# Front of a hybrid encoder layer rewritten with channels on partitions, key tiles of 512 frames in plain order

**Profiler page.** How to read it: one execution, slowest core, us unless ns; L and a number is a source line. 1 busy time by engine, 2 the same in 40 slices (tenths; PEclk the granted TensorE clock), 3 DMA queues, 4 the chain that set the end, 5 groups by cost and what they waited for, 6 DMA issues and landing times. The chain is left out here.

```text
span 2406.1 us, 39296 instructions; the slowest of 8 cores (2380.0 to 2406.1 us)
## 1 busy us (share of the span) xinstructions
PE 2150.0 (89%) x13711; PEld 1254.6 (52%) x13711; DVE 984.7 (41%) x1959; ACT 797.2 (33%) x2027; POOL 339.5 (14%) x406
## 2 busy tenths in 40 slices
PE   2799999999958889888456989999999999999999
PEld 0344444444424445444244646666666666666666
DVE  1234444434346888888444643333333333200000
ACT  1244545445455667676453331111111111000000
POOL 2000000000012434343213420000000000000000
PEclk9899999999989999999778999999999999999999
DMA  9957656767394554430595963334345553155552
GB/s 182 178 97 132 92 117 117 110 101 116 62 156 91 79 72 62 62 62 19 98 167 128 197 167 71 71 72 74 75 75 99 95 95 71 48 125 127 123 127 63
DMA packets 165968, 245.01 MB, mean 102 GB/s; under 512 B 75600, under 2 KB 127568, under 8 KB 159440
## 3 DMA queue, kind: packets, MB, share of 16 engines
q0 software_dynamic: 83904, 119.55, 31.4%
q1 hardware_dynamic: 81872, 122.95, 23.0%
HBM read 313.95 MB, written 48.05 MB: 150 GB/s over the span
## 5 line engine op out<-in xcount | busy, mean ns | idle before, releaser
L430 PE MATMUL pKV<-reg,hnT 128*128 128x512 bf16 (+1 forms) x2112 | 481.9, 388 | 36.9 <-DMA reg<-w_in 36.9
L430 PEld LDWEIGHTS pKV<-reg,hnT 128*128 128x128 bf16 (+1 forms) x2112 | 208.4, 100 | 282.3 <-issue 58.3
L1112 PE MATMUL pA<-hb,wg 128*128 128x364 bf16 (+1 forms) x2112 | 346.0, 317 | 0.3 <-ACT hb L1159 0.3
L1124 PE MATMUL pC<-hb,wu 128*128 128x364 bf16 (+1 forms) x2112 | 346.0, 317 | 0.0
L1140 PE MATMUL pSS<-reg,mix 128*128 128x364 bf16 (+1 forms) x2112 | 324.6, 317 | 0.0
L1112 PEld LDWEIGHTS pA<-hb,wg 128*128 128x128 bf16 x2112 | 206.3, 98 | 118.5 <-issue 0.6
L1124 PEld LDWEIGHTS pC<-hb,wu 128*128 128x128 bf16 x2112 | 206.6, 98 | 117.8
L1140 PEld LDWEIGHTS pSS<-reg,mix 128*128 128x128 bf16 x2112 | 206.6, 98 | 117.9
L1174 ACT ACTIVATE sg<-tg 128x364 f32<-128x364 f32 x132 | 66.6, 505 | 572.2 <-DVE tg L1218 572.2
L783 PE MATMUL pX<-reg,wc 128*128 128x390 bf16 (+1 forms) x1152 | 230.4, 321 | 17.8 <-DMA wc<-w_in 9.8
L374 DVE SCALAR_TENSOR_TENSOR kbf<-pKV,rk,gkb 128x128 bf16<-128x128 f32 (+1 forms) x264 | 74.3, 344 | 266.3 <-ACT rk L297 266.3
(11 more groups left out here) (138 smaller groups left out, 2227.5 us busy)
## 6 DMA issues: line engine op xcount, KB each, us to landing
xb<-x_ctx SPq DMA_DIRECT2D x32, 1024.0 KB, 9.2
wg<-w_gatec POOLq DMA_DIRECT2D x44, 512.0 KB, 5.0
wu<-w_upc POOLq DMA_DIRECT2D x44, 512.0 KB, 7.2
mix<-w_downc POOLq DMA_DIRECT2D x16, 1408.0 KB, 11.5
wc<-w_in POOLq DMA_DIRECT2D x24, 512.0 KB, 14.9
reg<-x_ownT SPq DMA_DIRECT2D x16, 544.0 KB, 6.5
x_keep<-reg SPq DMA_DIRECT2D x16, 544.0 KB, 6.6
hb<-x_keep SPq DMA_DIRECT2D x16, 544.0 KB, 4.5
```

What stands on the lines that cost most here:

```text
L430: ins = pe.matmul(pKV[use % 4][:R, :], lhsT=lhs(kc), rhs=w[wi][:, kc, :], start=kc == 0, stop=kc == 15)
L1112: ins = pe.matmul(pA[k % 2][:, :n], lhsT=wg[f % 3][:, kc, :], rhs=hb[:, kc, T0:T0 + n], start=kc == 0, stop=kc == 15)
L1124: ins = pe.matmul(pC[k % 2][:, :n], lhsT=wu[f % 3][:, kc, :], rhs=hb[:, kc, T0:T0 + n], start=kc == 0, stop=kc == 15)
```

**Old kernel.**

| profiled execution | |
|---|---|
| its own time | 2407.68 us |
| span, slowest core (all cores) | 2406.1 us (2380.0 to 2406.1) |
| PE busy | 2150.0 us, 89% |
| DVE, ACT, POOL busy | 984.7, 797.2, 339.5 us |
| granted PE clock, mean | 0.965 |

**Task.**

```python
hn = rmsnorm(x, g_norm1)                       # D_MODEL = 2048
q, k, v, gb, gc, hc = split(hn @ w_in)         # six parts of 1024 columns
q = rmsnorm(q per head, g_q); k = rmsnorm(k per head, g_k)   # 8 heads x 128
# stick-breaking attention, strictly causal, keys = cached + new
z = q . k / sqrt(128)
log_1mb = where(mask, log_sigmoid(-z), 0)
after = reverse_cumsum(log_1mb) - log_1mb
o_attn = (exp(log_sigmoid(z) + after) masked) @ v
# short convolution
u = gc * hc
o_conv = gb * (w0*u[t-2] + w1*u[t-1] + w2*u[t])
x = x + concat(rmsnorm(o_attn), rmsnorm(o_conv)) @ w_out
x = x + (silu(h2 @ w_gate) * (h2 @ w_up)) @ w_down      # h2 = rmsnorm(x), D_FF = 5632
```

**Change tried.**

`stage_a` and `stage_mix` become one `stage_front` in one block. x arrives transposed from the host (channels on partitions); its mean square comes from 16 matmuls with a matrix of ones per block of 128 frames, and the factor lies on all partitions. Keys and queries are projected with the weights stationary, so they come out with channels on partitions, and their norm comes from one more matmul with ones. Values keep frames on partitions, with every second frame of 256 as stationary columns (a strided operand). A tile is 512 frames in plain order: 8 key jobs of one head each, then 8 value jobs of 128 frames by 512 columns; queries of all own frames come after tile 8, the sample. hn of the own frames stays in SBUF (`hown`). Weights, cached keys and values are laid out by the host in the order in which they are read. In the attention the queries 512 to 1023 go first for each head, keys and values of a head are held once, in quarters that are reloaded as they come free, and the convolution fills from step 0 with up to 7 matmuls a step. The sample's cached keys come transposed from the host.

```diff
+        jobs = []
+        for t in range(9):
+            jobs += [("K", t, h) for h in range(8)]
+            for half in range(2):
+                if t < 8:
+                    jobs += [("V", t, (half, q, m)) for q in range(2) for m in range(2)]
...
+        jobs += [("Q", ct, h) for h in range(8) for ct in range(3)]
...
+        for a in range(4):
+            for w_ in ("sq", "ss", "r", "h0", "h1"):
+                put(-1, w_, a)
+        for t in range(1, 9):
+            base, step = tile_start[t] - 16, 4
+            for i in range(4 if t < 8 else 1):
+                a = 4 * t + i
+                put(base + step * i - 1, "sq", a)
+                put(base + step * i, "ss", a)
+                put(base + step * i, "r", a)
+                put(base + step * i + step // 4, "h0", a)
+                put(base + step * i + step // 2, "h1", a)
...
-            for s in range(2):
+            for s in (1, 0):
...
-            if it >= 18:
-                fill[it] = min({0: 8, 128: 7, 256: 6, 384: 4}[units[it]['c0']], 1152 - n)
+            fill[it] = min({0: 7, 128: 6, 256: 5, 384: 4}[units[it]['c0']], 1152 - n)
...
+        def a_sp(sp):
+            def load_x(a):
+                if a >= 2:
+                    sp.wait_ge(s_h, a - 1)
...
+            sp.dma_start(out=g1T[:], in_=d["g1T"][:, :]).then_inc(s_c0, 16)
+            load_x(0)
+            load_x(1)
+            for nm, t in consts[1:]:
...
+        def load_kv(sp, h, q):
...
+            if h > 0:
+                s, P = (1, 4 * q) if q >= 2 else (0, 4 * q)
+                sp.wait_ge(s_O, unit_at[h - 1, s, P] + 1)
...
+            def load_keys(c):
+                if c >= 2:
+                    pool.wait_ge(s_S, first_smp + c)
+                pool.dma_start(out=kc[c % 2], in_=d["ckT"][15 - c]).then_inc(s_ck[c % 2], 16)
...
+                if it == first_smp - 24:
+                    load_keys(0)
+                    load_keys(1)
+                    for c in range(5):
+                        load_values(c)
...
+            def sums(a):
+                n = cols(a)
+                pe.wait_ge(s_xq, a + 1)
+                if a >= 1:
+                    pe.wait_ge(s_lx, a)
+                for k in range(16):
+                    ins = pe.matmul(pX1[:, (a % 4) * 128:(a % 4) * 128 + n], lhsT=onesb[:, :], rhs=xsq[:, k, :n], start=k == 0, stop=k == 15)
+                ins.then_inc(s_ss, 1)
+
+            def key_sums(n, w):
+                pe.wait_ge(s_kq, n + 1)
+                if n >= 2:
+                    pe.wait_ge(s_ln, n - 1)
+                pe.matmul(pN[n % 2][:, :w], lhsT=onesb[:, :], rhs=ksq[n % 2][:, :w], start=True, stop=True).then_inc(s_N, 1)
...
+            for J, (kind, t, a) in enumerate(jobs):
+                for what, b in ev.get(J, ()):
+                    if what == "ss":
+                        sums(b)
+                n = no[J]
+                if kind == "K":
+                    if a == 0:
+                        pe.wait_ge(s_h, min(4 * t + 4, NP))
...
+                    for k in range(16):
+                        if k == 8 and pend:
+                            key_sums(*pend.pop(0))
+                        if kind == "K":
+                            ins = pe.matmul(out[:, :w_], lhsT=wk[a][:, k, :], rhs=hT[t % 2][:, k, :w_], start=k == 0, stop=k == 15)
+                        elif kind == "V":
...
+                            lhs = hT[t % 2][:, k, q * 256 + m:q * 256 + m + 255:2] if t < 8 else hT[0][:, k, :64]
+                            ins = pe.matmul(out[:R, :], lhsT=lhs, rhs=wv[half][:, k, :], start=k == 0, stop=k == 15)
...
+                        ins = pe.matmul(pS[b][:, m, c0:512], lhsT=kTh[:, P * 256 + m:P * 256 + m + 255:2],
+                                        rhs=qT[:, h, u['s'] * 512 + c0:(u['s'] + 1) * 512], start=True, stop=not u['mask'])
...
+        def a_act(act):
+            def event(what, a):
+                n = cols(a)
+                if what == "sq":
+                    act.wait_ge(s_x[a % 2], 16 * (a // 2 + 1))
+                    if a >= 1:
+                        act.wait_ge(s_ss, a)
+                    act.activation(out=xsq[:, :, :n], in_=xs[a % 2][:, :, :n], func=AF.Square).then_inc(s_xq, 1)
...
+            for J in range(NJ + 1):
+                for what, a in ev.get(J, ()):
+                    if what == "r":
+                        event(what, a)
+                if pend:
+                    factor(pend.pop(0))
+                if J < NJ:
+                    if jobs[J][0] == "V":
+                        values(J)
+                    else:
+                        squares(J)
+                        pend.append(J)
+                for what, a in ev.get(J, ()):
+                    if what == "sq":
+                        event(what, a)
...
+                for k in range(0, 8) if what == "h0" else range(8, 16):
+                    ins = dve.scalar_tensor_tensor(out=hT[t % 2][:, k, i * 128:i * 128 + n], in0=xs[a % 2][:, k, :n], scalar=g1T[:, k:k + 1],
+                                                   in1=rbx[a % 2][:, :n], op0=ALU.mult, op1=ALU.mult)
```

More of the change, by code:

```diff
@@ L86, in tr @@
[L86 to L104, removed]
@@ new lines, in stage_front @@
+        hown = sb("hown", [128, 16, NCV], BF, es)
+        qT = sb("qT", [128, 8, NOWN], BF, es)
+        knew = sb("knew", [128, 8, 128], BF, es)
+        vnew = sb("vnew", [128, 1024], BF, es)
+        cpT = sb("cpT", [128, 16], F32, es); csT = sb("csT", [128, 16], F32, es)
+        loc = sb("loc", [128, 10496], BF, es)
+        mixf = mix[:, :, :].rearrange("p a b -> p (a b)")
+        mixA, mixC = mix[:, 0:8, :], mix[:, 8:16, :]
+        wk = [regf[:, h * 2048:(h + 1) * 2048].rearrange("p (k n) -> p k n", n=128) for h in range(8)]
@@ new lines, in stage_front @@
+        rbx = [regf[:, 47104 + i * 256:47360 + i * 256].bitcast(F32) for i in range(2)]
+        lnx = [regf[:, 47616:47872].bitcast(F32)]
+        hT = [mixf[:, i * 8192:(i + 1) * 8192].rearrange("p (k t) -> p k t", t=512) for i in range(2)]
+        vst = [loc[:, i * 1024:(i + 1) * 1024].rearrange("p (h m c) -> p h m c", h=4, m=2) for i in range(4)]
+        v32 = [loc[:, 4096 + i * 1024:5120 + i * 1024].bitcast(F32) for i in range(2)]
+        lnk = [loc[:, 6144 + i * 1024:7168 + i * 1024].bitcast(F32) for i in range(2)]
@@ new lines, in stage_front @@
+        rk = [loc[:, 8192 + i * 1024:9216 + i * 1024].bitcast(F32) for i in range(2)]
+        kTh = regf[:, 16384:20480]
+        Vh = regf[:, 20480:24576].rearrange("p (a b) -> p a b", b=256)
+        wc = [regf[:, 24576 + i * 2048:26624 + i * 2048].rearrange("p (k n) -> p k n", n=128) for i in range(4)]
+        kc = [regf[:, i * 2048:(i + 1) * 2048].rearrange("p (h t) -> p h t", t=256) for i in range(2)]
+        vc = [regf[:, 4096 + i * 2048:6144 + i * 2048].rearrange("p (m n) -> p m n", m=2) for i in range(5)]
@@ new lines, in stage_front @@
+        ef = [regf[:, 32768 + i * 1536:34304 + i * 1536].rearrange("p (a b) -> p a b", b=512) for i in range(4)]
+        tt = [regf[:, 38912 + i * 512:39424 + i * 512] for i in range(2)]
+        lg = [regf[:, 39936 + i * 512:40448 + i * 512] for i in range(2)]
+        rr = [regf[:, 40960 + i * 512:41472 + i * 512] for i in range(2)]
+        osq = regf[:, 41984:43008].bitcast(F32)
+        wt = [loc[:, i * 1024:(i + 1) * 1024].rearrange("p (m t) -> p m t", m=2) for i in range(3)]
+        o32 = [loc[:, 3072 + i * 1024:4096 + i * 1024].bitcast(F32) for i in range(2)]
@@ new lines, in stage_front @@
+        c32 = loc[:, 5120:5900].bitcast(F32)
+        u32 = [loc[:, 5900 + i * 780:6680 + i * 780].bitcast(F32) for i in range(2)]
+        t1 = loc[:, 7460:8228].bitcast(F32)
+        oc32 = [loc[:, 8228 + i * 768:8996 + i * 768].bitcast(F32) for i in range(2)]
+        osqc = regf[:, 14336:15104].bitcast(F32)
+        bank = [ps(f"bk{i}", [128, 512], F32, es) for i in range(4)]
+        pS = [ps(f"pS{i}", [128, 2, 512], F32, es) for i in range(2)]
+        pK = [pS[0][:, 0, :], pS[0][:, 1, :], pS[1][:, 0, :]]
@@ new lines, in stage_front @@
+        jobs += [("Q", ct, h) for h in range(8) for ct in range(3)]
+        NJ = len(jobs)
+        no, nk, nv = [], 0, 0
+        for kind, t, a in jobs:
+            if kind == "V":
+                no.append(nv)
+                nv += 1
+            else:
+                no.append(nk)
+                nk += 1
+        at = {job: J for J, job in enumerate(jobs)}
+        k_last = {t: no[at["K", t, 7]] for t in range(9)}
+        v_last = {t: no[at["V", t, (1, 1, 1) if t < 8 else (1, 0, 0)]] for t in range(9)}
@@ new lines, in stage_front, with width, put @@
+        tile_start = {t: at["K", t, 0] for t in range(9)}
+        q_cols = [[(0, 0, 3)], [(384, 3, 3)], [(768, 6, 2), (1024, None, 1)]]
+        q_span = [(0, 384), (384, 384), (768, 320)]
+        def width(J):
+            kind, t, a = jobs[J]
+            return 512 if t < 8 and kind == "K" else 64 if kind == "K" else q_span[t][1]
+        NP = 33
+        ev = {}
```

(244 more changed lines are left out.)

1089 lines of the change are left out of this document (409 added, 680 removed).

**Predicted.** PE was taken to bound the kernel before the attention, with PE and DVE both above 85% busy in it. Terms of +35 - 10 - 18 - 40, about -35 us, took 2408 to 2375 us, range 2315 to 2430.

**Effect.** Slower: a run takes 3.7% more time than it did.

The changed kernel takes 2494.68 us (median of four runs, 2494.11 to 2496.64) against 2407.04 us: a ratio of 1.037, 95% interval 1.035 to 1.039. It is slower, and the forecast was 2375 us. The profiled execution has a span of 2493.4 us, 87.3 us more than the 2406.1 us of before.

What follows compares the result with a forecast made beforehand.

Steps and rivals of the forecast that it cites:

- The stops themselves: Projections: PE stands still for an evacuation and a square, about 3.1 us, for 27 blocks: 85 us lost.
- a stop costs its own length: Projections: each stop was priced at about 3.1 us, 85 us for 27 blocks, with nothing added for matmuls behind it.
- the way to the other side: Projections: repeated stops lower PE's clock and strided weights load slowly, 60 us more: 2435 us; chance of slower 0.14.
- strided stationary operands that load slowly: Projections: strided key and value weights load slowly, costing 60 us together with the lower clock.
- the start: Before the projections: first key matmul near 53 us, where useful work effectively began near 90; 30 us gained.
- The attention: Attention: with the fill spread over all 192 steps, 455 us instead of 473.
- The wait of 10.7 us for the values: Start of the attention: the 10.7 us wait for v_keep goes, counted as -10 in the sum.
- The sample: Sample part: DMA still sets about 5.5 us a step, 95 us instead of 135.
- the wait for cached keys: Sample part: the 41.6 us of waits for ck mostly go, as keys come transposed and values load early.
- the end of the projections: Projections: they end near 705 us, 35 us later than before.
- the net of PE's own work: Projections: transposes of 58 us go, sums of 35 and 19 us replace them; net about nothing.

Runs made afterwards that it cites:

- stops of 1.9 to 2.6 us: Changed kernel with the square cut in two, the first 8 of 16 chunks one job earlier: 2447.31 us, 1.0171 of the kernel before.

**Why the prediction was wrong.**

**The main cause.** The changed kernel is 87 us slower because its attention begins 121 us later, and that is mostly a stop between jobs that recurs for every frame block. ACT (ScalarE) squared a block of 128 frames behind its work on the output of one job (0.60 us behind a key job), and PE (the matmul engine) asked for the square before the next: 28 stops, 86.3 us, and behind 21 of them matmuls at half clock. With the square moved one job earlier and nothing else changed, the attention began at 685.0 us and not at 807.4 (686.8 in the kernel before), and the kernel took 2368 to 2371 us, 125 us less, and was faster than the kernel before by 1.5%.

**The stops themselves were foreseen and rightly sized.** The prediction put 27 of them at 3.1 us, 85 us, from the length of an evacuation and of a square; 28 stops of 86.3 us were measured.

**The step that failed in its mechanism: a stop costs its own length.** The sum held nothing for what a stop leaves behind. Behind a stop of 2.80 us, eight matmuls of 512 columns took 3.57 us and not 1.89, at a granted clock of 0.50. In all it cost 37 us on top of the 86: 123 us went with the stops, and 21 slow stretches of about 1.7 us are 36 us. The prediction had the falling clock only as the way to the other side, together with strided stationary operands that load slowly, at 60 us. The clock's part belonged in the sum; the other part did not come (weight loads of 104 ns for the strided values against 102 for the keys). The Trainium skill, in "TensorE: Matmul & The Clock Gate", Part 1, describes a throttled default state that activity releases, with 1.2 and 2.4 GHz as its two levels. The trace agrees on the levels: 0.50 in the three busy microseconds behind a stop, 1.00 between the stops.

**The step that failed by most: the start, mis-sized by 44 us.** The first key matmul was forecast at 53 us and came at 97.5. The forecast counted the four blocks of x and a head's weights and overlooked that PE first waits for all 14 small constants, 13 of which were now issued behind two 1 MB loads of x, while 8 MB of weights moved. The last of them ended PE's wait at 65.9 us; in the kernel before, DVE had it at 9.1 us. The loads of x had landed by 15.9 us, so it was the weights that the constants waited beside: from 20 to 60 us the weights' queue moved 1255 packets with 6.43 MB and the constants' queue 1257 with 0.47 MB. The Trainium skill, in "DMA: Bandwidth & Descriptors", section on queues, rings and completion order, says that each DMA engine takes the queues it has work for in turn, a packet at a time. The trace agrees: 1255 packets against 1257. With the constants issued first and the weights held back until they had landed, the first key matmul came at 65.7 us and the kernel took 2462.8 us, 32 less; what each half of that edit gives alone was not run. The other 12 us lie with the loads of x: in that run PE waited 14.35 and 15.47 us for the third and the fifth block's squares, the third square itself for its load.

**A wait that was not seen: 15.2 us.** In the sample's key jobs, which are only 64 columns wide, DVE (VectorE) writes keys into four buffers that each wait for their store, and the stores came while query weights were loading (the DMA share was 0.81 from 700 to 740 us). PE then waited 15.2 us. It was there in every variant (11.3 to 16.2 us) and none of them changed its cause.

**The attention was about right.** Forecast were 455 us, measured 446, before 468. The wait of 10.7 us for the values at its start did go.

**The sample was mis-sized by 20 us, and its gain by 27.** Forecast were 95 us to the rear, measured 114.5; the gain was put at 40 us, from 135, but the same stretch of the kernel before measures 127.0, so 12.5 were gained. The forecast took 5.5 us a step and the wait for cached keys as mostly gone, but the same bytes still cross with two buffers of keys: a load took 10.1 us to land (9.3 before), and PE waited 49.3 us for them, 7.7 more than before. Taking 256 transposes off PE did not take that wait away. Whether a third buffer of keys would was not tried.

**Together.** The attention began 102 us later than the 705 us forecast for the end of the projections (807.4). Of these 44 are the start, 37 the clock, 15 the store and 1 the stops; 5 are not assigned. In the sum for the whole kernel that is 96 us (121 lost where 25 was forecast: 35 less the 10 of the values' wait); the sample adds 27, the attention takes 4 off, and this is the 120 us between 2375 and 2494.7.

That the net of PE's own work is near nothing held roughly: up to the first attention score PE was busy 585.5 us in the kernel before and 571.1 with the square moved earlier, at clocks of 0.96 and 0.98. With the square earlier and the constants first the kernel took 2340.7 us, 2.5% below the kernel before (1.9 to 3.2%): the loss was in when things are asked for, and not in the new layout.

**What to carry to other kernels.**

Where one engine issues a small request into another's stream, look at what that engine does last before it: a helper that sits behind the work on the output of job n, and is needed ahead of job n+1, stops the main engine each time, however idle the helper's engine is on average (ACT was busy 31% of the span). Price such a stop of PE at its length and, for the share of stops behind which the clock falls, about 1.7 us more: here 37 us on 86 for stops near 3 us (21 of 28), 12 on 63 for stops of 1.9 to 2.6 us (7 of 28). Look for half-clock stretches inside PE's busy time, in the granted clock or in the length of a known run of matmuls. Issue small loads that everything waits for ahead of the bulk loads of every queue, and not only ahead of those of their own.

**What was unexpected of the hardware.**

- The length of a stop did not decide whether matmuls fell to half clock behind it: behind stops of 1.94 us, of 2.55 us and of 3.41 us some did and some did not, in the same execution. What decides it was not found. Whole stops were followed by slow matmuls in 21 of 28 cases on every core, stops shorter by about 0.85 us each in 7 or 8 of 28, and a slow stretch cost about 1.7 us in either kernel. So stops shorter by 24 us in total (86.3 to 62.6) saved 47 us.
- Small loads were late by tens of us beside bulk ones of another queue: `masksb`, 256 KB, took 39.1 us to land, and 3.5 us in the kernel before, where the constants went first. SP's issuing slowed as well: each of the last five constants took it 2.50 to 4.34 us, against 0.43 in the kernel before.
- Values with every second frame as the stationary operand cost nothing visible: in the changed kernel those weight loads took 104 ns on average and the contiguous ones of the key jobs 102.
